# A delta rule's triangular inversion: first four levels on 32x32 tiles of the array instead of 64x64

## The diff under test

In the first four levels each 64x64 product of a slot's half is replaced by two 32x32 products on its diagonal: four products per slot, on the tiles (0,0), (1,1), (2,2) and (3,3) of a 4x4 division of the array. `small_tiles` issues them. The off-diagonal 32x32 blocks are no longer written to PSUM in these levels; the masks of these levels do not select them. Level 4 and the last step stay on 64x64 tiles. The order of waits and semaphore increments is the same.

```diff
+    def small_tiles(self, pe, bk, q, lhs, rhs):
+        for k in range(4):
+            r, c = slice(k * 32, k * 32 + 32), k % 2 * 32
+            ins = pe.matmul(bk[r, q * CR + c:q * CR + c + 32], lhs(r, c), rhs[r, c:c + 32], start=True, stop=True)
+        return ins
...
                 for q in range(4):
+                    if lv < 4:
+                        ins = self.small_tiles(pe, bank[g], q, lambda r, c: nn[r, 4 * g + q, r], tuc[:, 4 * g + q, :])
+                        continue
                     for r in (lo, hi):
                         ins = pe.matmul(bank[g][r, q * CR:(q + 1) * CR], nn[r, 4 * g + q, r], tuc[r, 4 * g + q, :], start=True, stop=True)
...
-                for q in range(4):
-                    ins = self.tiles(pe, bank[g], q * CR, upd[:, 4 * g + q, :], ye[:, 4 * g + q, :])
-                ins.then_inc(S["i_wt"], 1)
-                for q in range(4):
-                    ins = self.tiles(pe, bank[2 + g], q * CR, ye[:, 4 * g + q, :], upd[:, 4 * g + q, :])
-                ins.then_inc(S["i_w"], 1)
+                for a, b, bk, name in ((upd, ye, bank[g], "i_wt"), (ye, upd, bank[2 + g], "i_w")):
+                    for q in range(4):
+                        if lv < 4:
+                            ins = self.small_tiles(pe, bk, q, lambda r, c: a[r, 4 * g + q, c:c + 32], b[:, 4 * g + q, :])
+                        else:
+                            ins = self.tiles(pe, bk, q * CR, a[:, 4 * g + q, :], b[:, 4 * g + q, :])
+                    ins.then_inc(S[name], 1)
```

## The program it belongs to

```python
lower = jnp.where(strict, jnp.einsum('bhncd,bhnsd->bhncs', kb, k) * decay, 0.0)
eye = jnp.eye(C, dtype=lower.dtype)        # C = 64
rhs = jnp.concatenate([v * beta[..., None], kb * jnp.exp(g)[..., None]], axis=-1)
sol = lax.linalg.triangular_solve(eye + lower, rhs, left_side=True, lower=True,
                                  unit_diagonal=True)
u, w = sol[..., :DV], sol[..., DV:]
```

## Where the time went without the edit

| | |
|---|---|
| time, median of 3 | 1356.2 us |
| the profiled execution's own time | 1357.68 us |
| its span | 1355.7 us |
| PE busy | 1234.9 us (91%), 9265 instructions |
| VectorE busy | 550.1 us (41%) |
| ScalarE busy | 377.7 us (28%) |
| L428 64x64 update products | 1280 records, 42.0 us busy, mean 219 ns |
| L446 64x64 Y products | 640 records, 23.4 us busy, mean 220 ns |
| granted TensorE clock, mean | 0.968 |

### Profiler output for the unedited kernel

One profiled execution on the slowest core, in us unless ns is written; L12 is line 12 of the kernel. 1 busy time (PEld: TensorE's weight loads), 2 busy tenths in 40 slices (PEclk: granted clock), 3 DMA queues, 4 the chain that ended last, 5 costly groups with the idle time before them and its releaser, 6 DMA issues. The chain is left out here.

```text
span 1355.7 us, 22652 instructions
## 1 busy us (share of the span) xinstructions
PE 1234.9 (91%) x9265; PEld 729.5 (54%) x9265; DVE 550.1 (41%) x1092; ACT 377.7 (28%) x687; POOL 110.0 (8%) x164
## 2 busy tenths in 40 slices
PE   6999889898999999999999998996999999999930
PEld 4444756565777476575856754553444444444410
DVE  3227644445301375656857544442111111111118
ACT  4264424242223251624416221111111111111103
POOL 0000000000000010100101000002222222222100
PEclk9999999999999999999999998997999999999975
DMA  5200000003000201101105043006899988898527
GB/s 220 68 0 14 22 18 2 2 2 104 10 1 1 79 18 32 32 17 31 33 9 206 5 145 124 31 17 232 286 325 326 324 316 318 309 324 319 201 103 301
DMA packets 114162, 167.04 MB, mean 123 GB/s; under 512 B 11286, under 2 KB 96796, under 8 KB 108956
## 3 DMA queue, kind: packets, MB, share of 16 engines
q1 hardware_dynamic: 104860, 148.98, 31.5%
q0 software_dynamic: 9216, 16.80, 3.3%
HBM read 157.34 MB, written 25.18 MB: 135 GB/s over the span
## 5 line engine op out<-in xcount | busy, mean ns | idle before, releaser
L750 PE MATMUL bank<-hT_or_x,w_three 128*128 128x512 f32 x384 | 177.8, 599 | 4.1 <-ACT gdn_raw L653 2.1
L2072 PE MATMUL bank<-w_gate_up_early,lru_w_or_z 128*128 128x512 f32 x256 | 115.7, 606 | 1.8 <-DVE lru_w_or_z L2183 1.8
L2072 PE MATMUL bank<-mixT,lru_w_or_z 128*128 128x512 f32 x256 | 112.5, 592 | 0.0
L750 PEld LDWEIGHTS bank<-hT_or_x,w_three 128*128 128x128 f32 x384 | 68.9, 192 | 70.0 <-issue 66.4
L2146 ACT ACTIVATE lru_w_or_z<-bank 128x512 f32<-128x512 f32 x32 | 19.1, 597 | 275.2 <-PE bank L2066 275.2
L1097 PE MATMUL bank<-hT_or_x,w_three 128*128 128x512 f32 x192 | 89.9, 607 | 0.0
L2221 DVE COPY ex_hid_t<-bank 128x256 f32<-128x256 f32 x32 | 13.6, 425 | 187.7 <-PE bank L2077 187.7
L2072 PEld LDWEIGHTS bank<-w_gate_up_early,lru_w_or_z 128*128 128x128 f32 x256 | 49.6, 194 | 64.6 <-issue 64.6
L2072 PEld LDWEIGHTS bank<-mixT,lru_w_or_z 128*128 128x128 f32 x256 | 48.6, 190 | 61.2 <-issue 61.2
L1092 PE MATMUL bank<-arena 64*64 64x64 f32 x1280 | 62.5, 222 | 6.0 <-ACT arena L1401 5.3
L603 POOL TENSOR_TENSOR gdn_work<-gdn_work,cons_sb 128x512 f32<-128x512 f32 x8 | 12.8, 1622 | 647.9 <-ACT gdn_work L675 647.9
(11 more groups left out here) (395 smaller groups left out, 1912.4 us busy)
## 6 DMA issues: line engine op xcount, KB each, us to landing
w_gate_up_early<-moe_w_gate SPq DMA_DIRECT2D x16, 1024.0 KB, 5.6
w_gate_up_early<-moe_w_up SPq DMA_DIRECT2D x16, 1024.0 KB, 10.2
w_down_early<-moe_w_down SPq DMA_DIRECT2D x16, 1024.0 KB, 12.1
mixT<-moe_w_gate SPq DMA_DIRECT2D x16, 1024.0 KB, 5.7
mixT<-moe_w_up SPq DMA_DIRECT2D x16, 1024.0 KB, 10.3
ex_w_down<-moe_w_down SPq DMA_DIRECT2D x16, 1024.0 KB, 12.1
w_three<-w_in SPq DMA_DIRECT2D x18, 512.0 KB, 3.8
fin_y<-expert_rows SPq DMA_DIRECT2D x8, 1024.0 KB, 13.3
```

The costliest lines, as they stand in the source:

```text
L750: ins = pe.matmul(self.bank[b0 + half][:], wqkv[:, m, kt, :], self.hT[:, kt, half * HALF:(half + 1) * HALF], start=kt == 0, stop=kt == KT - 1)
L2072: ins = pe.matmul(bank[gb][:], xt[:, b, kt, :], W[w][0][:, kt, :], start=kt == 0, stop=kt == KT - 1)
```

## Measured

The kernel now needs 2.8% more time.

The kernel became slower: 1393.22 us (median) against 1356.12 us, a ratio of 1.0276 with a 95% interval of 1.0259 to 1.0293, so 37 us more, about 9 us for each of the four heads. One of the four executions, at a lower granted clock (0.904), took 1431.24 us and is not in the ratio. The prediction was 1347 us (1343.5 to 1364).

A forecast was written before the change was run, and what follows sets the result against it. TensorE was taken to bound the inversion only just, with VectorE setting the levels after the change. Savings of 2.4 us per head, 9.7 over four heads, were taken as 9 us: likeliest 1347 us, range 1343.5 to 1364.

The forecast's parts named there:

- Step 1: Inversion, plain level: TensorE needs about 3.0 us (1.91 update plus 1.10 Y products), VectorE alone about 2.6 us.
- Step 2: First four levels' products: four tiles stream together, update group 0.95 instead of 1.91 us, Y 0.5 instead of 1.1.
- Step 3: First four levels: VectorE then sets the pace, saving 2.4 us per head, 9.7 us over four heads.
- The strongest other way: Inversion products: issue-bound records at about 25 ns, update +1.3 us, Y +0.65 us per level; near 1380 us; slower: 0.24.

## Looking back

### Why the prediction was wrong

**The main cause.** The first four levels of the inversion with the change are bound by the supply of instructions to TensorE, which arrives in packets of 16 KB, 256 instructions. The 32x32 products double the instructions of these levels, and the array finishes a packet's 128 records (a record is one matmul, which has one weight load) faster than the next packet comes. The trace shows TensorE idle for 31.5 us ahead of these products, 18 times, with nothing else that it waited for; each time it went on 2.2 to 2.7 us after an instruction packet had started to move, and within a head the idle times are 127, 128, 254 or 255 records apart. The packets start 3.5 to 4.1 us apart in the first head. The sum agrees: levels 0 to 3 of the first head hold 768 small records and 24 others, 6.2 packets, and took 22.96 us, 3.7 us each. Before there were 408 records, 3.2 packets, in 15.45 us.

The four heads in the traces before and after, in us, from the first product of level 0 to that of level 4, and from there to the end of the last step:

| head | levels 0 to 3 before | after | level 4 and last step before | after |
|---|---|---|---|---|
| 1 | 15.45 | 22.96 | 5.36 | 6.96 |
| 2 | 15.45 | 22.15 | 5.36 | 6.23 |
| 3 | 15.45 | 22.47 | 5.36 | 7.34 |
| 4 | 17.72 | 27.88 | 5.36 | 6.29 |

Levels 0 to 3 lost 31.4 us, and their idle time put down to issue rose by 30.0 us (from 1.8 to 31.8 us). Level 4 and the last step, which the change leaves alone, lost 5.4 us to a lower clock. Together these are 36.8 us of the 37 us that were measured. Three kernels bear it out. With half of the products left out on the same 32x32 tiles, so that there are no more instructions than before, the levels of the first three heads took 12.5 us and the kernel 1350.7 us: it is not the tiles. With two of the four levels changed the kernel took 1371.3 us. With eight useless 1 us products a head put in between, the clock stayed up, and the levels still took 23.8 us in the first head and the kernel 1393.3 us: it is neither the array's work nor mainly the clock. No run changed the supply by itself: one with 3072 semaphore increments for the added instructions was meant to, and was far too slow to tell (1779.7 us). Why the packets come no faster is open. It is not their size alone, as one takes about 1 us to move.

The Trainium skill ("Runtime: NRT & Kernel Launch", Instruction fetch mechanics) says that instructions are refilled in blocks of 16 KiB, 256 instructions, and that the cost of crossing from one block to the next is mostly hidden. The trace agrees with the size of the block; by the 31.5 us of idle time at block boundaries it is not hidden here, and the measurement decides.

**Step 1, TensorE sets the pace and VectorE is close behind: right.** With half of the products on 32x32 tiles the first head's levels took 12.5 us, where the sum made of VectorE's rows gave 15.45 - 2.4 = 13.0 us, and TensorE waited on VectorE and ScalarE.

**Step 2, four tiles stream together, so that a group costs half: right in the main, and a little too bold.** A record came in 9 ns inside a burst (64 in 0.75 us) against 29 ns on 64x64 tiles. The forecast of 0.95 us for the 128 records of a level's update products asked for 7.4 ns each. But the reason given for the 29 ns, two tiles' streaming, is not shown: with the columns streamed cut from 64 to 32 on 64x64 tiles it stayed at 29.2 ns.

**Step 3, VectorE then sets the levels, 2.4 us less a head: this step failed.** The sum had no term for the instructions themselves, and their supply set the levels in VectorE's place: they took 6.7 to 10.2 us a head more. Its size stood in the trace of before: 96 records and as many weight loads in a plain level of 3.0 us are 192 instructions, or 4 us for a packet of 256, and three heads ran without a gap at just that rate. The fourth head already had two idle times put down to issue, 1.8 us in all, each ending 2.2 to 2.6 us after the start of an instruction packet, and took 17.72 instead of 15.45 us. The page of before has them at the update products:

```profile
L428 PE MATMUL bank<-gdn_work 64*64 64x64 f32 x1280 | 42.0, 219 | 2.1 <-issue 1.8
```

Whoever halves the time of these products and doubles their number asks for four times that rate.

**The strongest other way, that TensorE takes no record faster than one in about 25 ns: the right direction by the wrong mechanism.** It came to a time near 1380 us, and that this lies near the 1393 us measured is luck. (Its own increases, 1.3 and 0.65 us a level over 16 levels, add up to 31 us, which gives 1387.) There is no such floor in the array, as the 9 ns show; the 29 ns that a record took on average (22.96 us over 792 records) are made of bursts and gaps. The range's upper bound of 1364 us left this way's own time outside, though slower had a chance of 0.24. The Trainium skill ("TensorE: Matmul & The Clock Gate", Wait — 56ns, not 53.3ns?) states that start to start never drops below about 25 ns; for products on four different tiles the trace disagrees, with 9 ns.

**The clock, which the prediction left out.** It fell from 1.00 (2.4 GHz) to 0.50 (1.2 GHz) when TensorE had stood idle in these gaps, and level 4 to the last step took 6.2 to 7.3 us instead of 5.4. This is a second part of 0.9 to 2.0 us a head, not the main one. It is not tied to the gaps alone: with half of the products left out, the first head had none, but TensorE waited up to 1.34 us on VectorE, the clock fell to 0.50 as level 4 began, and the same stretch took 6.6 us. So the 9 us that were forecast would likely not have come in full with instructions enough either; that kernel, at the old number of instructions, gained 4.8 us (1350.69 against 1355.46).

### What to carry to other kernels

Count instructions as well as columns: in a stretch of small float32 products (two matmuls and two weight loads each), divide the instructions that it will have after the change by 256 and multiply by 3.7 us, the pace of this kernel's first head. That is a floor. Here it was 6.2 x 3.7 = 22.9 us where the stretch took 15.45 us, so smaller tiles could only slow it. Idle time put down to issue that returns at equal counts of instructions, in the middle of a group that waits for nothing, is the sign. Look for it in the page of before: a few such idle times there say that the stretch is already at the edge. Smaller tiles can pay where they don't raise the number of instructions; the only run here that shows it (4.8 us gained) leaves out half of the products.

### What the runs showed of the hardware that was not expected

- Products of 32x32 on the four diagonal tiles come at 9 ns a record with its weight load, 64 in 0.75 us, as long as instructions are there.
- TensorE's instructions came in packets of 16 KB that took about 1 us to move and started 3.5 to 4.1 us apart in the first head with the change, where the clock was 0.72 on average, and 3.3 to 4.1 us apart with useless products added, where it was 1.00. All 20 idle times put down to issue in the delta rule with the change ended 2.2 to 2.7 us after the start of one.
- A record on 64x64 tiles took 29.2 ns whether it streamed 32 columns or 64, and in either order of tiles, and 54 ns with the clock at 0.50.
- A semaphore increment on TensorE's own queue cost 138 ns (3072 of them, 423.7 us), what the lower clock cost the products included.
- After gaps of 2 us, which came behind bursts in which TensorE had been busy, the granted clock was 0.50; 33 us of useless products (an estimate, 32 of 1.02 us) kept it at 1.00 in the first head and left the total where it was.
- With the columns in halves on 64x64 tiles, one gap of 2.5 us came with 20.5 us at a clock of 0.50, which began in the gap, and the head's levels took 36.9 us instead of 25.7.
